# Moving modulation pieces out of an attention loop, and cutting a down projection into halves

### Which function is being tuned?

```python
def second_block(x, c, ctx, c_ctx, ...):
    cond_x, cond_c = silu(c), silu(c_ctx)[None]
    for layer in range(2):
        mod_x = split((cond_x @ w_mod[layer] + b_mod[layer])[:, None, :], 6, axis=-1)   # w_mod: 1024 x 6144
        mod_c = split((cond_c @ w_mod[layer] + b_mod[layer])[:, None, :], 6, axis=-1)
        hx, hc = adaln(x, norm1_g[layer], mod_x[0], mod_x[1]), adaln(ctx, norm1_g[layer], mod_c[0], mod_c[1])
        mix_x, mix_c = token_mixing(hx, hc, ...)
        x = x + mod_x[2] * mix_x
        x = x + mod_x[5] * channel_mix(adaln(x, norm2_g[layer], mod_x[3], mod_x[4]), layer, ...)
        if layer == 0:
            ctx = ctx + mod_c[2] * mix_c
            ctx = ctx + mod_c[5] * channel_mix(adaln(ctx, norm2_g[layer], mod_c[3], mod_c[4]), layer, ...)

def swiglu(t, w1, w3, w2):            # w2: 2816 x 1024, the down projection
    return (silu(t @ w1) * (t @ w3)) @ w2
```

### What does the change do?

Of the 20 pieces, the MLA loop keeps two (steps 2 and 13) and retention its four. Fourteen move: one after the sums of squares that open the odd layer, two behind the first gate products of GLA, one at the end of each of the eight GLA steps, and three before the last two turns of the GLA output. In the dense FFN of the second block the down product of each output tile is made for tokens and context one after the other, 256 columns each, two output tiles sharing a bank; the residual sums and the squares of the next norm take all of the tokens first and then the context.

```diff
-FILL = {"attention": 16, "ret": 4}
+MLA_FILL = (2, 13)
+FILL = {"attention": len(MLA_FILL), "ret": 4, "odd": 1, "gla_gates": 2, "gla": 8, "odd_mix": 3}
...
-        "n2_0": [...], "n1_1": [(hf, q) for q in range(4) for hf in range(2)],
+        "n2_0": [...], "n1_1": ONE + [(1, q) for q in range(4)],
...  TensorE, ffn, the down projection
-                    every = range(KD)
+                    every = [(hf, m0) for hf in range(halves) for m0 in range(KD)]
...
-                        if halves == 1:
-                            key, at, last = m0 // 2, (m0 % 2) * T, m0 % 2 == 1
-                        else:
-                            key, at, last = m0, 0, True
-                        if key not in us:
-                            us[key] = take(tag, "down", key, bank=(4 + key) % 8)
-                        u = us[key]
-                        m = mm3(ps[:, u.bank, at:at + halves * T],
+                        if (hf, m0 // 2) not in us:
+                            us[hf, m0 // 2] = take(tag, "down", hf, m0 // 2, bank=(4 + m0 // 2 + 4 * hf) % 8)
+                        u = us[hf, m0 // 2]
+                        m = mm3(ps[:, u.bank, (m0 % 2) * T:(m0 % 2 + 1) * T],
                                 lambda s: v[s][:, kk, m0 * P:(m0 + 1) * P],
-                                lambda s: g1[s][:, kt, :] if halves == 1 else g2r[s][:, kt % 4, :],
-                                kt == 0 and at == 0, kt == KF - 1)
-                        if kt == KF - 1 and last:
+                                lambda s: (g1[s][:, kt, :] if halves == 1
+                                           else g2r[s][:, kt % 4, hf * T:(hf + 1) * T]),
+                                kt == 0 and m0 % 2 == 0, kt == KF - 1)
+                        if kt == KF - 1 and m0 % 2 == 1:
                             full(m, u)
...  TensorE, attend_mla (ScalarE the same)
-                    fill(1)
+                    if n in MLA_FILL:
+                        fill(1)
                     turn_p(n)
...  TensorE, odd layer (ScalarE the same, in its own order)
             sum_squares("odd")
+            fill(FILL["odd"])
...
             gla_b(1)
+            fill(FILL["gla_gates"])
             tokens("odd_in", ("w_in_odd", 0), 6, ODD["v"] + 512, ODD["r"])
...
                 if n and d == 0:
                     gla_o(x - 1)
+                fill(FILL["gla"] // (2 * GH))
             for fp in range(2):
                 turn_mix("odd", po, fp, 8)
             gla_o(GH - 1)
+            fill(FILL["odd_mix"])
             for fp in range(2, 4):
                 turn_mix("odd", po, fp, 10)
...  VectorE, after the down projection
-                    for m in range(KD):
-                        u = look(dve, "ffn2", "down", m)
-                        for hf in range(2):
+                    for hf in range(2):
+                        for q in range(4):
+                            u = look(dve, "ffn2", "down", hf, q)
+                            for i in range(2):
+                                m = 2 * q + i
```

More of the change, by code:

```diff
@@ L111 @@
 NORM = {"even": ONE, "ffn0": ONE, "odd": ONE, "ffn1": ONE, "n1_0": [(1, q) for q in range(4)] + ONE,
-        "n2_0": [(hf, q) for q in range(4) for hf in range(2)], "n1_1": [(hf, q) for q in range(4) for hf in range(2)],
+        "n2_0": [(hf, q) for q in range(4) for hf in range(2)], "n1_1": ONE + [(1, q) for q in range(4)],
         "n2_1": ONE, "final": ONE}
@@ L606, in ffn @@
                         early()
-                    every = range(KD)
+                    every = [(hf, m0) for hf in range(halves) for m0 in range(KD)]
                     order = [(kk, x) for x in every for kk in range(2)] if tail else [(kk, x) for kk in range(2) for x in every]
                     pe.wait_ge(sig("hidden_ready"), hidden[0] + 2 * c + (2 if tail else 1))
-                    for n, (kk, m0) in enumerate(order):
+                    for n, (kk, (hf, m0)) in enumerate(order):
                         kt = 2 * c + kk
@@ L2472, in ffn1 @@
                 for q in range(4):
-                    u = look(dve, f"ffn{l}", "down", q)
+                    u = look(dve, f"ffn{l}", "down", 0, q)
                     v = res[:, 0, 2 * q:2 * q + 2, :].rearrange("p a b -> p (a b)")
@@ L2764, in _ @@
                     lo_upto(first_split["in1"] + 1)
-                    for m in range(KD):
-                        u = look(dve, "ffn2", "down", m)
-                        for hf in range(2):
[L2768 to L2776, removed]
+                    for hf in range(2):
[3 more added lines that the diff above has]
+                                m = 2 * q + i
+                                v = res[:, hf, m, :]
+                                ins = STT(out=v, in0=ps[:, u.bank, i * T:(i + 1) * T], scalar=gated(l, 5, hf, m),
+                                          in1=v, op0=ALU.mult, op1=ALU.add)
+                                if i == 0:
+                                    S(ins)
+                                else:
+                                    free(L, ins, u, "res_part")
                     dve.sem_inc(sig("residual"), 1)
```

### Where does the old version spend its time?

How to read it: one execution, slowest core, us unless ns; L and a number is a source line. 1 busy time by engine, 2 the same in 40 slices (tenths; PEclk the granted TensorE clock), 3 DMA queues, 4 the chain that set the end, 5 groups by cost and what they waited for, 6 DMA issues and landing times.

```text
span 2573.2 us, 35465 instructions
## 1 busy us (share of the span) xinstructions
PE 2420.0 (94%) x13296; PEld 2001.2 (78%) x13296; DVE 1759.9 (68%) x1895; ACT 1263.5 (49%) x1465; POOL 522.4 (20%) x407
## 2 busy tenths in 40 slices
PE   7999999999999988779999979889999999999997
PEld 5658998768997855658888868577888888888886
DVE  6556874467855756468645357657888888888886
ACT  6444434544443355332222134536777777777774
POOL 1003541004522000031002520002132132232231
PEclk9999999999999998789999989888999999999998
DMA  5573553414552310025555323015989989999894
GB/s 197 198 273 140 186 181 134 164 49 147 182 202 74 112 42 1 33 88 192 194 196 197 131 69 112 18 69 226 351 336 361 347 338 361 346 341 369 334 362 175
DMA packets 71465, 503.67 MB, mean 196 GB/s; under 512 B 8192, under 2 KB 8704, under 8 KB 11264
## 3 DMA queue, kind: packets, MB, share of 16 engines
q1 hardware_dynamic: 70128, 496.75, 53.1%
q0 software_dynamic: 1168, 4.66, 0.5%
HBM read 500.33 MB, written 1.05 MB: 195 GB/s over the span
## 4 chain that ended last, share of the span: by engine, by line
PE 83%; DVE 10%; ACT 4%; issue 2%; POOL 1%; DMA 0%; DVEq 0%; ACTq 0%; SPq 0%; PEldq 0%
PE ps L424 80%; DVE ring_r L2105 1%; PE ps L464 1%; DVE h L2083 1%; POOL h_r L1353 1%; DVE h L2081 1%; DVE areaA L2075 1%; PE ps L1178 1%; DVE h L2085 1%; ACT ring_hi L1470 1%; ACT h L1548 1%; DVE areaB L2597 1%; DVE temp L2168 0%; DVE h L2682 0%; PE ps L567 0%
## 5 line engine op out<-in xcount | busy, mean ns | idle before, releaser
L1470 ACT ACTIVATE ring_hi<-ring 128x2048 fp32r<-128x2048 f32 x427 | 808.9, 1895 | 556.1 <-PE ps L424 332.3
L2854 DVE TENSOR_TENSOR ring_r<-ring,ring_hi 128x2048 fp32r<-128x2048 f32 x264 | 619.6, 2350 | 119.5 <-ACT ring_hi L1470 116.8
L424 PE MATMUL ps<-ring_hi,extra_r 128*128 128x512 f32 (+2 forms) x1808 | 610.7, 394 | 34.2 <-DVE ring_r L2105 20.4
L2105 DVE TENSOR_TENSOR ring_r<-ring,ring_hi 128x2048 fp32r<-128x2048 f32 (+3 forms) x163 | 383.1, 2350 | 192.7 <-ACT ring_hi L1470 177.8
L424 PE MATMUL ps<-extra_r,ring_hi 128*128 128x256 f32 (+1 forms) x1432 | 462.8, 323 | 22.6 <-POOL h_r L1353 21.1
L424 PE MATMUL ps<-extra_r,ring_r 128*128 128x256 f32 (+1 forms) x1432 | 458.0, 320 | 0.0
L424 PE MATMUL ps<-h_r,ring_hi 128*128 128x256 f32 (+2 forms) x1400 | 445.7, 318 | 0.0
L424 PEld LDWEIGHTS ps<-ring_hi,extra_r 128*128 128x128 f32 x1808 | 342.7, 190 | 109.4 <-DVE ring_r L2105 23.8
L424 PE MATMUL ps<-ring_r,extra_r 128*128 128x512 f32 (+2 forms) x1104 | 425.0, 385 | 0.0
L424 PEld LDWEIGHTS ps<-extra_r,ring_hi 128*128 128x128 f32 x1432 | 273.9, 191 | 46.5 <-POOL h_r L1353 24.3
L424 PEld LDWEIGHTS ps<-extra_r,ring_r 128*128 128x128 f32 x1432 | 273.9, 191 | 19.0
(11 more groups left out here) (356 smaller groups left out, 3147.9 us busy)
## 6 DMA issues: line engine op xcount, KB each, us to landing
ring<-in_experts SPq DMA_DIRECT2D x264, 1024.0 KB, 4.9
ring<-in_stream SPq DMA_DIRECT2D x202, 1024.0 KB, 4.9
ring<-in_stream SPq DMA_DIRECT2D x6, 512.0 KB, 3.6
ring<-in_stream SPq DMA_DIRECT2D x2, 576.0 KB, 3.8
res<-in_xT SPq DMA_DIRECT2D x1, 1024.0 KB, 5.8
res<-in_ctxT POOLq DMA_DIRECT2D x1, 1024.0 KB, 7.4
h<-in_consts POOLq DMA_DIRECT2D x2, 512.0 KB, 5.1
areaB<-in_cond_rows POOLq DMA_DIRECT2D x1, 1024.0 KB, 7.1
```

Of the source, the lines that this page charges most:

```text
L424: return pe.matmul(o, l, r, start=start, stop=stop, skip_group_check=True)
L1470: return act.activation(dst, src, ACT.Copy)
L2105: L.tell(TTN(ring_lo[:, s, 0:n], ring[:, s, 0:n], ring_hi[:, j % HIS, 0:n].bitcast(F32), ALU.subtract), "weights_lo")
L2854: TTN(ring_lo[:, s, :], ring[:, s, :], ring_hi[:, j % HIS, :].bitcast(F32), ALU.subtract).then_inc(sig("weights_lo"), 1)
```

### How fast was the old version?

| | us |
|---|---|
| median of 3 runs (lowest, highest) | 2574.99 (2574.89, 2575.2) |
| profiled execution, its own time | 2574.99 |
| its span | 2573.2 |
| TensorE busy | 2420.0 (94%) |
| VectorE busy | 1759.9 (68%) |
| ScalarE busy | 1263.5 (49%) |
| GpSimd busy | 522.4 (20%) |
| TensorE's wait for the GLA scaling (VectorE, L2499), two waits | 4.5, the longest 3.2 |
| TensorE's last down products end, first product of the next norm's output | 1493.57, 1508.72 |

### What was expected?

TensorE was taken to bound the kernel nearly everywhere. MLA loop -16, GLA loop +10, gates +4 and end +2 us made about 0 for the moves; the halved projection's +6 us gave 2581 us, range 2570 to 2590 us.

### Did it help?

The kernel now needs 0.61% more time.

The kernel took 2590.43 us (median of 5 runs, 2585.85 to 2593.52) against 2575.15 us (median of 5): 15.3 us longer, ratio 1.0061 with a 95% interval of 1.0049 to 1.0073. The profiled execution took 2590.83 us, its span 2589.0 us against 2573.2.

| stage, between the same instructions | before, us | after, us | difference |
|---|---|---|---|
| start to the first scores of the MLA loop | 113.70 | 114.70 | +1.0 |
| MLA loop, first scores to the first retention scores | 52.66 | 46.38 | -6.3 |
| retention to the third input product of the odd layer (one piece added) | 280.83 | 280.88 | 0 |
| from that product to the start of the GLA loop (two pieces added) | 65.82 | 73.93 | +8.1 |
| GLA loop to the output projection (eleven pieces added) | 46.79 | 56.58 | +9.8 |

A forecast was written before the change was run, and what follows sets the result against it.

The forecast's parts named there:

- TensorE bounds the MLA step, and without a fill it falls to 2.1 us; fourteen steps save 16 us: MLA loop: scores start 3.10 us apart, 1.47 us of it the piece; fourteen steps at about 1.1 us save some 16 us.
- VectorE and its hand-overs hold the step: MLA loop without a fill: VectorE, busy about 1.65 us of a step, and its hand-overs hold it at some 2.1 us.
- The two pieces behind the gates cost 4 us, as ScalarE is behind with its exponentials and the second piece needs the bank that it empties: Behind the GLA gates: two pieces run while ScalarE is behind, the second needing the bank it empties; about +4 us.
- The eight pieces in the GLA loop cost 10 us, the three at the end 2 us, and the one at the start of the odd layer nothing: GLA loop: 11.8 us of pieces, 2 us hidden, +10 us; end: 3 us wait filled, +2 us; odd layer's start: free.
- The moved pieces come out at about 0: All fourteen moved pieces: the MLA loop's saving and the costs at the new places sum to about 0 us.
- The halved projection costs 6 us: Second block's dense FFN, down projection: 528 products of 0.228 us become 1056 of 0.119 or 0.120 us; +6 us.
- The new order of the squares hides nothing: Second block's dense FFN: the sums of squares run after the projection either way, so their new order hides nothing.

### Why was the prediction right in its direction and wrong in its size?

The prediction was 2581 us, with a range of 2570 to 2590; the kernel took 2590.43 us. It forecast a slowdown, but less than half of what came: 6 us of 15. That the direction was right is in part luck: the 6 us were all the halved projection's, and about 12 of the 15 us came from the moves, which were forecast at nothing.

The main cause of the loss is that the pieces had kept TensorE busy in the MLA loop, at a granted clock of 1.00, and that longer waits, mostly for ScalarE, now stop it there and at the pieces' new places, after which the granted clock is at half for microseconds. With the pieces moved and everything else as before, the kernel took 2590.09 us against 2574.83. With the change complete, but with small products ahead of every MLA step, one gate piece put behind the projection that follows it, and small products in the wait between the last pieces, it took 2576.25 us against 2574.87, and its trace shows a clock of 1.00 in all three places. By the traces 11.8 us of this came from these places; another 3.5 us came from stretches that the run did not change, where the clock happened not to fall. That run changed the pauses and the clock together, so it prices both. In the loop the trace of the change separates them: the same two steps took 4.56 us at a clock of 1.00 and 5.18 us at 0.50, although the pauses were longer at 1.00.

- *TensorE bounds the MLA step, and without a fill it falls to 2.1 us; fourteen steps save 16 us.* This is the step that failed. It took the clock as given. The loop shrank by 6.3 us, from 52.66 to 46.38. TensorE lost 1.47 us of work in each of fourteen steps, and the pauses at the loop's start, 0.95, 0.88 and 0.26 us before, were 0.94, 0.58 and 1.80 us; the granted clock fell from 1.00 to 0.50, and its mean over the loop was 0.68. A transpose then took 0.63 us instead of 0.38 to 0.41. With small products in the pauses the clock stayed at 1.00 and the loop took 40.15 us. Its step took 2.28 us, as did the two steps at full clock in the change itself, which had no small products. So the fallen clock took 6.2 us of a gain of 12.5.
- *VectorE and its hand-overs hold the step.* Nearly. At full clock the step was 2.28 us rather than 2.1, and its last wait was for ScalarE: the exponential of the scores stands behind that of a decay table, which waits 1.85 us for VectorE. Fourteen steps that are 0.18 us longer make 2.5 of the other 3.5 us of the forecast 16; the last microsecond was not traced.
- *The two pieces behind the gates cost 4 us, as ScalarE is behind with its exponentials and the second piece needs the bank that it empties.* The wait for the bank was right and the size too small: 8.1 us. What ScalarE did ahead of the copy was the split of a weight, 1.91 us; its exponentials had ended 0.2 us before that. The wait was 2.42 us, and the clock behind it was 0.50, so that the piece took 1.93 us instead of 1.07 and the start of the projection ran slow. With the second piece put behind the projection the two cost 2.5 us. Of the 5.6 us between the two, the wait is 2.42; the slow products come to some 3 us, an estimate from their distances in the trace (nine products 0.43 us apart instead of 0.23, and 2.74 us from the piece to the next product instead of 1.5).
- *The eight pieces in the GLA loop cost 10 us, the three at the end 2 us, and the one at the start of the odd layer nothing.* About right: the loop and what follows it grew by 9.8 us for eleven pieces of 1.47 us, 16.2 us of work, so 6.4 us fitted into waits. The loop alone grew by 10.3 us (31.54 to 41.81 us, up to the small products that both kernels have behind its last step). From there to the output projection it took 14.77 us instead of 15.25, so the 2 us of the three pieces did not show: before, TensorE waited there 3.23 us for VectorE and then ran at a clock of 0.50, and the pieces filled that wait. But the end is not safe: the second of the three pieces waits 1.9 us for its bank, and in three of the five traces that have this wait the clock fell behind it and the same stretch took about 59.7 us instead of 56.6. From retention to the odd layer's third input product nothing was lost (280.88 against 280.83 us). The piece that went ahead of the odd layer even kept the clock at 1.00 there, where a wait of 2.13 us had been followed by 0.50 before; that gained nothing, as TensorE then waits 1.66 us for VectorE's part of a weight in both.
- *The moved pieces come out at about 0.* At full clock they do, in the profiled executions: the loop saves 12.5 us, and from the odd layer's third input product to the output projection it loses 124.90 - 112.61 = 12.3 us. As changed, they lost about 12 us in the profiled execution.
- *The halved projection costs 6 us.* It costs 4.1 us alone (2578.92 against 2574.83 us), 3.5 us in the trace. TensorE was full before and after; what was mis-sized is the time of a product of 256 columns, 0.117 us here and not the 0.120 that the prediction took. Two of them take 0.234 us against 0.228 for one of 512, and 528 such pairs make 3.4 us.
- *The new order of the squares hides nothing.* Right: the 32 products of the sums of squares still follow the projection as one block, 7.69 us before and after.

The Trainium skill, in TensorE: Matmul & The Clock Gate, under "HAM oscillation — how this bites in real kernels", describes a loop whose waits for DMA make the clock fall in every turn. Here the trace agrees in part: the granted clock was 0.50 behind pauses of 1.80 and 2.42 us. But the waits were for ScalarE, and in the sixteen steps of the loop the clock fell twice, not in every step.

What stays open: with only the MLA loop kept busy, the profiled execution gained 6.2 us in that loop, which would make 2590.43 - 6.2 = 2584.2 us; the median of the runs was 2586.43 us, and single executions lay between 2582.66 and 2592.6 us. One trace shows one execution, and where the others lost their time was not seen. For the same reason it is open how much of the 14 us that came back in all three places is theirs in a usual execution.

### What carries over to other kernels?

Filler work inside a loop of small dependent steps may be what holds TensorE's clock: before taking it out, add up the pauses that will be left, and reckon with products that take almost twice their time behind them (1.93 us instead of 1.07). The same work put into a wait that is already long costs little: three pieces in a wait of 3.23 us cost nothing where the clock held. At the place where the work goes, look for the buffer that its consumer must empty: two pieces in a row with one bank between them cost a wait for an engine that has its own queue to finish (2.42 us behind the gates), and the single pieces of the GLA loop, with other products between them, had no such wait. A product cut into halves along its columns cost a little even where nothing waits (0.234 us for two of 256 columns against 0.228 for one of 512), so it needs a wait that it shortens.

### What did the runs show of the hardware?

I had not expected pauses this short to be followed by the half clock: 2.42 us behind the gates (granted clock 1.00 before it, 0.51 behind it), and 1.80 us in the MLA loop, with 0.94 and 0.58 us of waits shortly ahead. The second fall in that loop came behind waits of 1.35, 1.32 and 0.33 us, while 0.95 and 0.88 us at the loop's start before, with 2.1 us of work between them, left the clock at 1.00. The same pause is not always followed by a fall: 1.87 to 1.88 us at the end of GLA was followed by slow products in three traces and not in two others, and a wait of 1.75 us for GpSimd behind retention by a clock of 0.50 in seven traces and by 1.00 in one. The Trainium skill, in TensorE: Matmul & The Clock Gate, under "Part 1: The HAM clock gate (the "warmup" mystery)", states that the clock has two levels, 1.2 and 2.4 GHz; the stretches here agree, as all that lie wholly on one side of a change show 0.50 or 1.00.
